# Four row groups at a time for the state inputs of the first half, another place for the second half of the final norm, x loads ahead of stores, and a scheduler with other costs

## The chip, the cores and the metric

The kernel runs on all 8 cores of one Trainium2 chip. Each core handles one prompt of 2048 positions and 16 of the 128 sample positions, with its own copy of the stream of weights; no core waits for another. The metric is the device time of the slowest core in microseconds.

## The reference, cut to what matters

```python
# one layer of four; a final RMSNorm follows the last
h = rmsnorm(x, norm1_g)
z = h @ w_in                                  # [B_c | C_c | v_c | u_ssm | gate_conv | gate_ssm]
ya = zb * conv3_causal(zc * zv)               # 512 channels
ys = S5(zu)                                   # h_t = Abar h_{t-1} + Bbar u_t ; y = Re(C h) + D u
gy = gelu(ys); ys = gy * sigmoid(gy @ w_glu + b_glu)
m = sigmoid(ga) * (ya @ w_branch[:512]) + sigmoid(gs) * (ys @ w_branch[512:])
x = x + m @ w_out
x = x + (silu(h2 @ w_gate) * (h2 @ w_up)) @ w_down,   h2 = rmsnorm(x, norm2_g)
```

The S5 state has 32 groups of 64 complex states; each group is fed by 16 channels and read by 16 channels.

## The kernel before, in words

Activations stand transposed: a partition is a channel, a column is a position. A core's positions are done in two halves of 1024 columns, each through all four layers; the second half takes the 16 sample columns along. The first half is cut into two blocks of 512 columns, the second into 384, 384 and 272. X holds the residual in f32, H the normed input in bf16, R sixteen tiles of intermediate results. All weights come by POOL's DMA queue into RING, six slots that are refilled in the order of use.

Everything is recorded as operations with reads and writes, and `Sched.finalize` (L134) makes of them one fixed instruction order per engine: a list scheduler that plays the program with a cost for each operation, always takes the ready operation that was recorded first, and guesses for a DMA a latency of 1900 ns (and 230 bytes per ns for large ones). The engines then follow that order strictly, whatever the true times are; an operation that waits holds all that stand behind it on its engine.

One layer's mixer goes: `zu` projection into R's tiles 8 to 11 (u); then for each f of four blocks of 128 channels:

- `stage_b` (L835): u times WBF gives the input of the states, for eight time steps s in a chunk. A state input contracts 32 channels only, so a matmul uses a quarter of the array's rows (a row group rg, at `tile_position=(32*rg, 0)`). Row groups 0 and 2 run beside each other, and then 1 and 3: two passes of 32 matmuls, into PSUM banks 0 and 1, where two row groups share a bank.
- `conv_proj` and `conv_rest`: the convolution branch, with projections into banks 4 to 7 (the first one into 2 and 3).
- `stage_a`: u times KF, the causal kernel within a chunk, into banks 2 and 3, in 12 matmuls of up to 512 columns.
- `scan` on VectorE: rotates the state inputs (two products of 128x1024 read from banks 0 and 1), runs the recurrence with TENSOR_TENSOR_SCAN, rotates back and writes HBF, the state before each chunk.
- `stage_d`: HBF times CAF is added to banks 2 and 3 (64 matmuls, four column groups beside each other); Gelu then moves them to R.

After the loop come the gates (`gg` units), the GLU (the first R,RING matmuls of a layer), the merge, `wout_and_norm` and `ffn`.

WBF, CAF, TW and KF are made anew for each layer by `prep_g`, mostly on VectorE, in the shade of the layer before; for layer 0 there is no such shade, and it runs at the start of the program, behind `params` (which makes AB from lam and sends a transposed copy through DRAM, `chd`). `sample_loads` fetches the sample states (SST, SCV) of a layer in the second half and casts them (SSTB).

At the end of the first half, `norm_block` with `half == 0` makes the final norm of two blocks: per tile kt one SCALAR_TENSOR_TENSOR into a free slot of SCR (ten slots), a store of it to yp, and the load of the second half's x into the columns of X that are read by then. The second half's first block was normed earlier from copies (HX); its blocks of 384 and 272 columns need these loads, and the block of 272 also `xs`, the sample columns. All loads and stores stand in SP's DMA queue in the scheduler's order.

## Time and profile before

| | |
|---|---|
| median of 3 runs (lowest to highest) | 3977.66 us (3686.79 to 4197.6) |
| the profiled execution | 3685.78 us |
| its span on the slowest core, core 5 | 3684.0 us |
| TensorE busy | 3531.0 us, 96% |
| VectorE / ScalarE busy | 1969.2 us / 1194.1 us |
| chain that ended last | TensorE 90%, DMA 3% |
| moved by DMA | 279.5 MB, mean 76 GB/s |

A row of a timeline gives start and length in us, engine, line, operation, tiles, shapes and count, and in brackets the idle time of the engine before it and what ended that. Most operations are recorded by helpers, so all matmuls have L401, all ScalarE operations L405 and most VectorE operations L412 or L418; the tiles tell them apart. `ps<-H,RING` is a projection of 8 tiles of H with weights from RING, `ps<-R,WBF` a state input, `ps<-HBF,CAF` the read-out of states, `ps<-R,KF` the causal kernel, `ps<-H,ONESB` the sum of squares of a norm.

### The profile page before, as it was taken

Reading aid. Unit: us, or ns where it says so; the run is one execution under the profiler, and the core shown is the slowest. Engines: PE = TensorE matmul, PEld = TensorE weight load, DVE = VectorE, ACT = ScalarE, POOL = GpSimd, SP = SyncE. Lnnn points to the kernel's source line nnn. Section 1 sums busy time; section 2 is a strip of 40 time slices with the busy share of each in tenths; the row PEclk is TensorE's granted clock in tenths of the full one; section 3 lists DMA queues with packets and bytes.
Section 4 is the critical chain, followed back from the end, with each engine's and each line's share of the span. In section 5 each row is a group of like instructions: output and inputs, shape, how many; then the busy total and the mean of one; then the engine's idle time right before and its main releaser. Section 6 shows DMA issues by size and latency. Waiting matters only on the chain.

```text
span 3684.0 us, 65802 instructions; the slowest of 8 cores (3677.5 to 3684.0 us)
## 1 busy us (share of the span) xinstructions
PE 3531.0 (96%) x23936; PEld 1970.0 (53%) x23936; DVE 1969.2 (53%) x3510; ACT 1194.1 (32%) x2263; POOL 274.5 (7%) x531
## 2 busy tenths in 40 slices
PE   4799999999999999999979999999999999999998
PEld 1444444444444444444446666666666666666665
DVE  5847337472555627365355572655627456374323
ACT  4424223341334323242233332334323342233212
POOL 1000000000000000000000000000000000000000
PEclk9899999999999999999989999999999999999999
DMA  5244444344444434354454343344434444333343
GB/s 115 49 75 70 78 71 78 69 75 70 75 78 81 75 64 72 71 99 76 74 130 78 69 83 65 64 88 73 75 64 70 82 74 77 58 73 70 68 79 80
DMA packets 99530, 279.51 MB, mean 76 GB/s; under 512 B 14352, under 2 KB 25488, under 8 KB 99216
## 3 DMA queue, kind: packets, MB, share of 16 engines
q0 software_dynamic: 72576, 243.30, 38.7%
q1 hardware_dynamic: 26640, 32.00, 2.8%
q8 instruction: 200, 3.28, 0.4%
q14 instruction: 114, 0.93, 0.1%
HBM read 508.55 MB, written 9.98 MB: 141 GB/s over the span
## 4 chain that ended last, share of the span: by engine, by line
PE 90%; DMA 3%; issue 2%; DVE 2%; ACT 2%; SPq 1%; DVEq 0%; ACTq 0%
PE ps L401 90%; DMA PRS<-chd 1%; ACT SCR L405 1%; DVE R L412 1%; DMA X<-xp 1%; DMA GS<-cst 0%; SPq L390 0%; ACT L405 0%; ACT R L405 0%; DMA R<-xp 0%; SPq L384 0%; DVE PRS L412 0%; DMA CIN<-xp 0%; DVE SCR L418 0%; DVE H L418 0%
## 5 line engine op out<-in xcount | busy, mean ns | idle before, releaser
L401 PE MATMUL ps<-H,RING 128*128 128x512 bf16 (+2 forms) x12160 | 2184.0, 339 | 49.9 <-ACT SCR L405 17.6
L401 PEld LDWEIGHTS ps<-H,RING 128*128 128x128 bf16 x12160 | 1181.1, 98 | 991.0 <-issue 83.3
L401 PE MATMUL ps<-R,RING 128*128 128x512 bf16 (+2 forms) x6400 | 1184.2, 338 | 4.9 <-ACT SCR L405 3.2
L405 ACT ACTIVATE SCR<-ps 128x384 f32<-128x384 f32 (+2 forms) x824 | 419.8, 514 | 1580.4 <-PE ps L401 1508.0
L401 PEld LDWEIGHTS ps<-R,RING 128*128 128x128 bf16 x6400 | 621.5, 98 | 495.4 <-issue 15.5
L412 DVE TENSOR_TENSOR R<-SCR,ps 128x272 bf16<-128x272 f32 (+2 forms) x520 | 296.2, 582 | 602.9 <-PE ps L401 563.6
L452 POOL DMA_DIRECT2D RING<-wseq x504 | 266.2, 528 | 3365.7 <-PE ps L401 3241.1
L412 DVE TENSOR_TENSOR X<-X,ps 128x512 f32<-128x512 f32 (+2 forms) x480 | 280.2, 584 | 406.3 <-PE ps L401 403.5
L412 DVE TENSOR_TENSOR SCR<-SCR,ps 128x512 f32<-128x512 f32 (+2 forms) x304 | 173.9, 581 | 261.2 <-PE ps L401 228.6
L405 ACT ACTIVATE H<-X 128x512 bf16<-128x512 f32 (+2 forms) x352 | 189.0, 543 | 287.1 <-DVE X L412 273.6
L412 DVE TENSOR_TENSOR PRS<-PRS 128x256 f32<-128x256 f32 (+2 forms) x391 | 194.0, 505 | 81.5 <-DMA PRS<-chd 56.9
L418 DVE SCALAR_TENSOR_TENSOR H<-X,PT,SCR 128x512 bf16<-128x512 f32 (+2 forms) x312 | 182.3, 644 | 25.5 <-ACT SCR L405 25.4
L401 PE MATMUL ps<-H,ONESB 128*128 128x384 bf16 (+2 forms) x360 | 117.0, 351 | 55.4 <-ACT H L405 53.5
L405 ACT ACT_TABLE_LOAD x67 | 86.0, 1283 | 138.7 <-PE ps L401 85.4
L405 ACT ACTIVATE R<-ps 128x512 bf16<-128x512 f32 (+5 forms) x164 | 79.1, 544 | 80.1 <-PE ps L401 79.8
L405 ACT ACTIVATE WBF<-PRS,MG 128x512 bf16<-128x512 f32 x128 | 92.1, 719 | 36.8 <-DVE PRS L412 32.2
L412 DVE TENSOR_TENSOR CIN<-ps,SCR 128x512 f32<-128x512 f32 (+2 forms) x80 | 46.7, 584 | 103.7 <-PE ps L401 103.7
L405 ACT ACTIVATE CAF<-PRS 64x512 bf16<-64x512 f32 x112 | 70.4, 629 | 97.8 <-DVE PRS L412 92.7
L412 DVE TENSOR_TENSOR R<-SCR 128x384 bf16<-128x384 f32 (+2 forms) x152 | 89.0, 586 | 14.0 <-DVE SCR L412 1.4
L401 PEld LDWEIGHTS ps<-H,ONESB 128*128 128x128 bf16 x360 | 34.3, 98 | 102.5 <-issue 83.7
L401 PE MATMUL ps<-R,WBF 32*128 32x128 bf16 (+1 forms) x2176 | 74.6, 217 | 14.7 <-DVE PRS L412 8.4
L412 DVE TENSOR_TENSOR PRS<-TW 128x16 f32<-128x16 f32 (+6 forms) x196 | 84.6, 460 | 7.6 <-issue 0.2
(90 smaller groups left out, 1266.6 us busy)
## 6 DMA issues: line engine op xcount, KB each, us to landing
RING<-wseq POOLq DMA_DIRECT2D x376, 512.0 KB, 6.1
RING<-wseq POOLq DMA_DIRECT2D x64, 384.0 KB, 4.8
RING<-wseq POOLq DMA_DIRECT2D x64, 320.0 KB, 4.1
X<-xp SPq DMA_DIRECT2D x8, 512.0 KB
PRS<-chd SPq DMA_DIRECT2D x32, 128.0 KB
yp<-SCR SPq DMA_DIRECT2D x16, 256.0 KB, 10.3
yp<-SCR SPq DMA_DIRECT2D x16, 192.0 KB, 2.0
GS<-bst SPq DMA_DIRECT2D x8, 256.0 KB
```

Source lines behind the costliest of these rows:

```text
L401: return S.op("pe", lambda e: e.matmul(out, lhsT=lhsT, rhs=rhs, start=start, stop=stop, **kw), reads=reads, writes=writes, mode=pmode(lhsT ...
L405: return S.op("act", lambda e: e.activation(out=out, in_=in_, func=func, **kw), reads=reads, writes=writes, cost=180.0 + 0.83 * numel(out) ...
L412: return vop(lambda e: e.tensor_tensor(out=out, in0=a, in1=b, op=op), out, reads, writes, bias)
L418: return vop(lambda e: e.scalar_tensor_tensor(out=out, in0=a, scalar=s, in1=b, op0=op0, op1=op1), out, reads, writes, bias, 1.1)
L452: S.op("pool", lambda e: e.dma_start(out=RING[:, slot, 0:n], in_=wseq[l, :, o:o + n]), writes=[("w", slot)], deps=deps, dma_sem=f"w{slot}" ...
```

## The change

Four things are changed.

1. The scheduler's costs: 3500 ns of latency for a DMA, 260 bytes per ns for those above 100 KB, and other costs for matmuls with a tile position. This alone moves instructions on all engines.
2. Extra dependencies: the negation of `stc` in `prep_g` waits for AB; three operations of `sample_loads` wait for FFN0, which is written by the second result of the next FFN.
3. The final norm's second block is written to R instead of SCR; all its stores, and those of the first block, stand behind the x loads. `xs` is loaded at the program's start and copied by ScalarE.
4. In the first half (`four`), `stage_b4` runs all four row groups beside each other into banks 0 to 3, 256 columns of each; `stage_y` does the work of `stage_a` and `stage_d` in the other 256 columns of the same banks, with 20 KF matmuls of up to 256 columns, one block of channels later than the scan.

```diff
-                if o.nbytes > 400000:
-                    pipe = max(pipe, end) + o.nbytes / 230.0
+                if o.nbytes > 100000:
+                    pipe = max(pipe, end) + o.nbytes / 260.0
                     end = pipe
-                end += 1900.0
+                end += 3500.0
...
-        cost = max(26.0, n * 0.23) if "tile_position" in kw else max(36.0, n / 2.4 + 1.0)
+        cost = max(7.0, n * (0.216 if two else 0.108)) if "tile_position" in kw else max(36.0, n / 2.4 + 1.0)
...
-        ts(stc[:, 1, :], stc[:, 1, :], -1.0, None, ALU.mult, ALU.bypass, kC + ["FFN0"], kC)
+        ts(stc[:, 1, :], stc[:, 1, :], -1.0, None, ALU.mult, ALU.bypass, kC + ["FFN0", "AB"], kC)
...
-        act(SSTB[:], SST[:], AF.Copy, ["SST"], ["SSTB"])
+        act(SSTB[:], SST[:], AF.Copy, ["SST", "FFN0"], ["SSTB"])
...
+            if half == 0 and c0:
+                ov, ok = R[:, kt, :].bitcast(F32), gk("R", kt, 0, NCOL)
+            else:
                 o = scr()
...
+            stt(ov[:, 0:n], xv, pcol(gname, gidx0 + kt), SCR[:, i, 0:n], ALU.mult, ALU.mult,
+                xk[kt][1] + ["PT"] + sk(i), ok + (["FGY"] if kt == 7 else []))
...
+                outs.append((kt, ov, ok))
                 if c0 == 0:
                     load(X[:, kt, 0:512], xp[1, :, kt, 384:896], xseg(kt, 0, 512))
                 else:
                     load(X[:, kt, 512:640], xp[1, :, kt, 896:1024], xseg(kt, 512, 128))
+                continue
...
+        for kt, ov, ok in outs:
+            store(yp[0, :, kt, c0:c0 + n], ov[:, 0:n], ok + ["FGY"])
...
+        def stage_b4(f):
+            S.group()
+            for s in range(T):
+                m = T - 1 - s
+                for ri in range(2):
+                    for rg in range(4):
+                        h = slice(32 * rg, 32 * rg + 32)
+                        mm(PS[:, rg, 128 * ri:128 * ri + 128], WBF[h, m, ri, f, :], R[h, UT + f, s * 128:(s + 1) * 128],
+                           s == 0 and ri == 0, s == T - 1, ["WBF", ("R", UT + f, s)], [("ps", rg)],
+                           tile_position=(32 * rg, 0), skip_group_check=True)
+            S.endgroup()
...
+        def stage_y(f):
+            hb = f % 2
+            for b in range(4):
+                S.group()
+                for tau in range(T):
+                    j0 = max(2 * b, tau)
+                    if j0 > 2 * b + 1:
+                        continue
+                    nn = (2 * b + 2 - j0) * 128
+                    mm(PS[:, b, 256 + (j0 - 2 * b) * 128:512], KF[:, f, tau, :], R[:, UT + f, (j0 - tau) * 128:(j0 - tau) * 128 + nn],
+                       tau == 0, False, [("KF", f)] + gk("R", UT + f, (j0 - tau) * 128, nn), [("ps", b)], skip_group_check=True)
+                S.endgroup()
+            for b in range(4):
+                ...
+            for bi in range(2):
+                act(R[:, YS + f, 512 * bi:512 * bi + 512].rearrange("p (b c) -> p b c", b=2), PS[:, 2 * bi:2 * bi + 2, 256:512], AF.Gelu,
+                    [("ps", 2 * bi), ("ps", 2 * bi + 1)], gk("R", YS + f, 512 * bi, 512))
...
-            stage_b(f)
+            (stage_b4 if four else stage_b)(f)
...
-            stage_a(f)
+            if not four:
+                stage_a(f)
             scan(f)
-            stage_d(f)
+            if not four:
+                stage_d(f)
+            elif f:
+                stage_y(f - 1)
             conv_rest(wbz, f)
...
+        if four:
+            stage_y(3)
...
+    load(X[:, :, 1024:1040], xs[:, :, :], [("X", kt, 5) for kt in range(8)])
...
-            load(X[:, :, 640:656], xs[:, :, :], [("X", kt, 3) for kt in range(8)])
+            act(X[:, :, 640:656], X[:, :, 1024:1040], AF.Copy, [("X", kt, 5) for kt in range(8)], [("X", kt, 3) for kt in range(8)])
...
-                load(X[:, kt, 656:1040], xp[1, :, kt, 0:384], xseg(kt, 656, 384))
+                load(X[:, kt, 656:1040], xp[1, :, kt, 0:384], xseg(kt, 656, 384), reads=gk("H", 7, *blocks(1)[2]))
```

**The start of the program.** On VectorE, the first operations of `params` (PRS, nine SCALAR_TENSOR_TENSORs) and the negation of the loaded `stc` (GS), before (-) and now (+):

```order
 L501 TENSOR_REDUCE MG<-IDF 128x2
 L412 TENSOR_TENSOR PRS<-PRS 128x64 x2
-L418 SCALAR_TENSOR_TENSOR PRS<-PRS 128x64 x4
-L415 TENSOR_SCALAR GS<-GS 128x256
-L418 SCALAR_TENSOR_TENSOR PRS<-PRS 128x64 x5
+L418 SCALAR_TENSOR_TENSOR PRS<-PRS 128x64 x9
 L415 TENSOR_SCALAR PRS<-PRS 128x64
```

The negation no longer stands within `params`; it now follows the copy of the transposed AB (SST<-ps). On TensorE at the same place, the sums of squares of the first two norms (ONESB; eight belong to a block), the transposes of AB (IDF) and the first projections, before:

```order
L401 MATMUL ps<-H,ONESB 128x512 x12
L553 MATMUL ps<-IDF,PRS 64x128 x4
L401 MATMUL ps<-H,ONESB 128x512 x2
L401 MATMUL ps<-H,RING 128x512 x16
L401 MATMUL ps<-H,ONESB 128x512
L401 MATMUL ps<-H,RING 128x512 x4
L401 MATMUL ps<-H,ONESB 128x512
L401 MATMUL ps<-H,RING 128x512 x116
L401 MATMUL ps<-R,WBF 128x128 x128
```

And now:

```order
L401 MATMUL ps<-H,ONESB 128x512 x14
L553 MATMUL ps<-IDF,PRS 64x128 x4
L401 MATMUL ps<-H,RING 128x512 x16
L401 MATMUL ps<-H,ONESB 128x512
L401 MATMUL ps<-H,RING 128x512 x4
L401 MATMUL ps<-H,ONESB 128x512
L401 MATMUL ps<-H,RING 128x512 x100
L401 MATMUL ps<-CAF,BXB 32x256 x24
L401 MATMUL ps<-H,RING 128x512 x8
L401 MATMUL ps<-CAF,BXB 32x256 x8
L401 MATMUL ps<-R,WBF 128x128 x64
```

Two more sums of squares stand ahead of the transposes, and the making of KF (CAF,BXB) stands ahead of the first state inputs instead of behind the second ones. On VectorE the powers of C (R<-R,AB and R<-R) and the table TW are now done ahead of the last power of B, not behind it.

**The last mixer of the first half.** On ScalarE, before: the cast of the sample states (SSTB) stands between the last copies of the scan (HBF<-HC) and the evictions of the gates (SCR<-ps):

```order
L405 ACTIVATE SCR<-ps 128x512 x2
L405 ACTIVATE R<-ps 128x512 x2
L405 ACTIVATE HBF<-HC 128x8
L405 ACTIVATE SSTB<-SST 128x512
L405 ACTIVATE SCR<-ps 128x512 x6
L405 ACTIVATE SCR<-ps,PT 128x512 x8
```

Now it stands in the FFN behind that mixer, after the second norm (SCR<-ps,EPSC):

```order
L405 ACTIVATE SCR<-ps,EPSC 128x512
L405 ACTIVATE SCR<-SCR 128x512
L405 ACTIVATE SCR<-ps 128x512 x2
L405 ACTIVATE EPSC<-EPSC 128x1
L405 ACTIVATE SCR<-ps 128x512 x4
L405 ACTIVATE SSTB<-SST 128x512
L405 ACTIVATE CAF<-GS 64x2x16x16
```

**The switch of halves.** In SP's queue, before (the last stores and loads of the first block and the first of the second; 128x512 and 128x128 are the columns loaded into X):

```order
L384 DMA X<-xp 128x512
L390 DMA yp<-SCR 128x512
L384 DMA X<-xp 128x512
L390 DMA yp<-SCR 128x512
L384 DMA X<-xp 128x128
L390 DMA yp<-SCR 128x512
L384 DMA X<-xp 128x128
```

And now all of the first and second block:

```order
L384 DMA X<-xp 128x512 x8
L390 DMA yp<-SCR 128x512 x8
L384 DMA X<-xp 128x128 x8
L390 DMA yp<-R 128x512 x8
L384 DMA X<-xp 128x384 x8
```

Loads and stores took turns, and now eight loads, eight stores and eight loads follow each other. On VectorE the second block's products of the final norm are now written to R, the last of them behind the eight products of the second half's next norm (H<-X 128x384):

```order
L418 SCALAR_TENSOR_TENSOR SCR<-X,PT,SCR 128x512 x2
L412 TENSOR_TENSOR X<-X,ps 128x512
L418 SCALAR_TENSOR_TENSOR SCR<-X,PT,SCR 128x512 x3
L418 SCALAR_TENSOR_TENSOR R<-X,PT,SCR 128x512 x7
L418 SCALAR_TENSOR_TENSOR H<-X,PT,SCR 128x384 x8
L418 SCALAR_TENSOR_TENSOR R<-X,PT,SCR 128x512
L418 SCALAR_TENSOR_TENSOR H<-X,PT,SCR 128x272 x8
```

Before, one row of eleven SCR products stood there, followed by the two rows of H products.

## Rows read from the trace of the kernel before

**Rows 1.** The page: the span, and busy time of each engine with its share.

```profile
span 3684.0 us, 65802 instructions; the slowest of 8 cores (3677.5 to 3684.0 us)
PE 3531.0 (96%) x23936; PEld 1970.0 (53%) x23936; DVE 1969.2 (53%) x3510; ACT 1194.1 (32%) x2263; POOL 274.5 (7%) x531
```

**Rows 2.** Busy time by stretch: length, engines, granted clock, DMA share, GB/s.

```profile
0.00:131.00 131.00, 58.21 (x334) 26.95 (x336) 87.44 (x191) 50.22 (x87) 13.66 (x37) 0.83 0.38 81
1830.00:1875.00 45.00, 19.12 (x77) 7.54 (x76) 17.91 (x28) 13.67 (x31) 1.58 (x3) 0.65 0.91 241
```

**Rows 3.** TensorE's timeline in the first layer.

```profile
92.70 3.93 PE L401 MATMUL ps<-R,WBF 32*128 32x128 bf16 x64 [6.02 <-ACT WBF L405]
...
130.41 1.06 PE L401 MATMUL ps<-R,WBF 32*128 32x128 bf16 x32
...
142.59 2.11 PE L401 MATMUL ps<-R,KF 128*128 128x512 bf16 x12
144.64 1.09 PE L401 MATMUL ps<-HBF,CAF 128*32 128x128 bf16 x64
...
186.93 15.70 PE L401 MATMUL ps<-R,RING 128*128 128x512 bf16 x72
```

**Rows 4.** Timelines of VectorE and POOL's DMA queue in the first layer.

```profile
28.11 0.29 DVE L415 TENSOR_SCALAR GS<-GS 128x256 f32<-128x256 f32 x1 [15.30 <-DMA GS<-cst]
34.42 0.53 POOL L452 DMA_DIRECT2D RING<-wseq  x1 [9.37 <-DMA X<-xp]
44.43 0.68 DVE L422 COPY SST<-ps 64x512 f32<-64x512 f32 x1 [0.96 <-PE ps L553]
58.06 1.29 DVE L412 TENSOR_TENSOR PRS<-PRS 128x512 f32<-128x512 f32 x2 [7.82 <-DMA PRS<-chd]
...
170.14 0.69 DVE L412 TENSOR_TENSOR HBF<-PRS 128x512 bf16<-128x512 f32 x1
```

**Rows 5.** VectorE's groups up to 180 us: busy us, mean ns, idle before.

```profile
L412 DVE TENSOR_TENSOR PRS<-ps,TW 128x1024 f32<-128x1024 f32 x8 | 9.7, 1218 | 0.2
L412 DVE TENSOR_TENSOR R<-R,AB 128x512 f32<-128x512 f32 x14 | 9.2, 682 | 0.0
L412 DVE TENSOR_TENSOR R<-R 128x256 f32<-128x256 f32 x18 | 7.5, 416 | 0.1
L412 DVE TENSOR_TENSOR CIN<-ps,SCR 128x512 f32<-128x512 f32 x8 | 5.5, 685 | 6.0 <-PE ps L401 6.0
```

**Rows 6.** TensorE's groups over the whole span, shapes kept apart.

```profile
L401 PE MATMUL ps<-H,RING 128*128 128x512 bf16 x4864 | 1079.7, 381 | 32.2 <-DVE R L412 16.7 <-DVE H L418 6.7 <-ACT SCR L405 6.6
L401 PE MATMUL ps<-H,RING 128*128 128x272 bf16 x2432 | 315.6, 279 | 8.7 <-ACT R L405 5.2 <-ACT SCR L405 3.5
```

**Rows 7.** TensorE's timeline: state inputs of the sample columns.

```profile
1949.15 0.36 PE L401 MATMUL ps<-R,WBF 32*128 32x16 bf16 x16
```

**Rows 8.** Timelines of ScalarE and TensorE, in the last layer of the first half.

```profile
1483.82 0.63 ACT L405 ACTIVATE SSTB<-SST 128x512 bf16<-128x512 f32 x1 [6.93 <-DMA SST<-sst]
1486.49 8.08 PE L401 MATMUL ps<-H,RING 128*128 128x512 bf16 x24 [6.57 <-ACT SCR L405]
1619.68 64.05 PE L401 MATMUL ps<-H,RING 128*128 128x512 bf16 x296 [2.10 <-DVE R L412]
```

**Rows 9.** Timelines of POOL's queue, ScalarE and TensorE at the switch of halves.

```profile
1835.38 0.53 POOL L452 DMA_DIRECT2D RING<-wseq  x1 [1.85 <-PE ps L401]
1869.99 0.20 ACT L405 ACTIVATE EPSC<-EPSC 128x1 f32<-128x1 f32 x1 [8.26 <-DMA X<-xs]
1874.06 13.48 PE L401 MATMUL ps<-H,RING 128*128 128x384 bf16 x80 [0.78 <-ACT SCR L405]
```

**Rows 10.** Stretches of the switch: length, engines, granted clock, DMA share, GB/s.

```profile
1830.00:1845.00 15.00, 9.33 (x49) 4.46 (x47) 8.68 (x13) 3.83 (x7) 1.58 (x3) 0.95 0.98 176
1845.00:1860.00 15.00, 6.23 (x16) 1.79 (x16) 4.51 (x6) 4.45 (x9) 0.00 (x0) 0.50 1.00 328
```

**Rows 11.** A stretch of the mixer of the second layer, first half.

```profile
541.00:610.00 69.00, 68.07 (x777) 34.99 (x775) 58.60 (x72) 23.42 (x40) 4.22 (x8) 1.00 0.39 74
```

45 lines of the change are left out of this document (27 added, 18 removed).

## The prediction

> **What bounds the kernel now.** I read the page's totals first: TensorE is busy for 3531.0 of 3684.0 us [rows 1], so only 153 us are idle, and a change can gain in two ways alone: fewer or shorter matmuls, or less of that idle time. The busy time by stretch shows where the idle time lies. In the first 131 us TensorE works 58.2, so 72.8 us are lost there; around the switch of halves it works 19.1 of 45, so 25.9 are lost [rows 2]. One gap of 6.57 us and one of 2.10 us stand in the last layer of the first half [rows 8]. That is 107 of the 153; the remainder is the drain at the very end and gaps under 2 us, which no part of the change is about.
>
> The sum is made against the profiled execution: 3685.8 us, of which 3684.0 are the span and 1.8 lie around it. The median of the three runs shown is 3977.66, their lowest 3686.79; the profiled one agrees with the lowest, and I forecast for an execution like it.
>
> **The start.** VectorE stood still for 15.30 us in the middle of `params`, because the negation of `stc` waited for its load [rows 4]; the change moves it out of the way. What is late next is TensorE: the transposes of AB now stand behind 14 sums of squares, and the 14th needs the third x load of the second block, whose landing frees a weight load at 34.42 [rows 4]. Two squares and two sums take about 1.6 us and the transposes 2, so VectorE's copy of the result (SST) starts near 38.1 instead of 44.43: 6.3 us of the 15.3. At 58.06 VectorE waited another 7.82 us for `chd` [rows 4]; the order now puts the powers of C and the table TW there, so I take this wait as gone. Of its 6.0 us of waits for projections [rows 5] I take 3 as gone. The last scan's final write, which ended at 170.8 [rows 4], then comes at 170.8 - 6.3 - 7.8 - 3 = 154. VectorE's work itself is unchanged; the powers of C (9.2 + 7.5 us) and six operations of 1024 columns on TW (1.22 each [rows 5]), 24 us in all, only move ahead of the first state inputs.
>
> TensorE can't be earlier than VectorE there. In the order, 208 projections of 512 columns stand between the first state inputs and the GLU (1079.7 / 4864 = 0.222 us each [rows 6]: 46 us), and four blocks of state inputs, KF and read-out at about 4.4 us: 64 us in all. The first state inputs need the last power of B. From the SST copy to them it was 92.70 - 44.43 = 48.3 us [rows 3, 4]; less 7.8 and 3, plus 24, that is 38.1 + 61.5, about 98 since VectorE's operations overlap a little. So the GLU can't begin before 162; the two engines take turns and the clock is low after the idle stretch (granted 0.83 over the 131 us [rows 2]), so I take 165. It began at 186.93 [rows 3]: **22 us gained**. Bounds: 6 (only the earlier SST copy counts) and 28 (VectorE alone decides: 154, then 1.1 of read-out and 16 projections, 159).
>
> **State inputs.** Two passes of 32 take 1.06 us each [rows 3], and the read-out, 64 matmuls of the same 128 columns on four column groups, takes 1.09. Nothing in the trace runs four row groups with 128 columns, and I take the read-out's time: 1.03 us saved per block of channels. Against it stand 20 KF matmuls for 12 over the same 4608 columns. At 2.4 GHz a matmul of 272 columns would take 0.113 us and takes 0.130 (315.6 / 2432 [rows 6]), so a short one costs 0.017 over its columns; eight more, and the others shortened, cost 0.2 us on the 2.11 [rows 3]. Net 0.83 us; the four blocks of the first layer are in the 22 us already, and the other 12 give **10 us**. Bounds: 12.4 (KF costs nothing more) and a loss of 2.4 (four groups no faster than two).
>
> Here a weight load stands before every matmul, and the trace can say whether it binds: 16 state inputs with 16 columns, each with weights of 128 columns on 32 rows, take 0.36 us [rows 7], 0.022 each, last one's latency included. So loads at two row groups need at most 0.022 us, and 64 of them 1.4 us even if four groups don't overlap any further: the saving would then still be 0.7 per block. The Trainium skill speaks against the change at this place: "TensorE: Matmul & The Clock Gate", section "LDWEIGHTS (loading the stationary operand)", says that a load of 32x128 takes as long as one of 128x128, since its 128 columns decide, and gives P / 1.2 ns, 107 ns. By that figure 64 loads one after the other would take an estimated 6.8 us, and no packing would help. The trace doesn't agree, by those 0.36 us; I keep the row's price.
>
> **The last layer of the first half.** The cast of the sample states waits 6.93 us for its load, the evictions of the gates stand behind it on ScalarE, and TensorE loses 6.57 us; the 24 matmuls after the gap take 8.08 us where 24 x 0.222 = 5.3 is usual [rows 6, 8]. The cast now stands in the FFN, where six evictions lie between it and its load. **9.3 us**, bounds 0 (something else late takes its place) and 9.3. The 2.10 us at 1619.68 [rows 8] had VectorE behind a load in the same way; with 3500 ns of latency assumed, those products stand later: **2.1 us**, bounds 0 and 2.1.
>
> **The switch of halves.** The block of 272 waited for `xs` until 1869.99, and the projections went on at 1874.06 [rows 9]. The transfers decide: from 1830 to 1845 the engines move 176 GB/s (four weight loads of 0.5 MB, the last issued at 1835.38 [rows 9], are among it), then 328 GB/s [rows 10]. With the new order eight x loads (2.1 MB), eight stores (2.1 MB) and eight small loads (0.5 MB) follow each other. By 1845 15 x 0.176 = 2.6 MB are moved, 0.5 MB of them ours; the other 4.2 MB take 12.8 us at 328 GB/s, about 1857.5. The first eight x loads are there at about 1850, and the block of 384 is normed meanwhile. What is late next is the last small load: its product in R writes FGY, so it waits for the first eight stores, and the load waits for it. I give product, issue, landing and square 3.5 us behind 1857.5; sums, Ln and eviction then let the projections go on at 1861.5: **12.5 us gained**. Writing to R costs nothing: it takes the place of a write to SCR, and a whole u projection stands between the stores from R and the convolution that writes there next. The copy of `xs` replaces a load; loading it at the start puts 64 KB among some 10 MB. Bounds: 0 (the wait for the stores eats it) and 24 (x goes first and lands by 1850).
>
> **New waits.** In the first half the first state inputs follow the u projection directly and wait for one eviction; 0.7 us in three layers costs **2 us**. Bounds: 0 and 8.
>
> Sum: 22 + 10 + 9.3 + 2.1 + 12.5 - 2 = 53.9; 3685.8 - 53.9 = **3632 us**.
>
> **The rivals.** *The start gains little*: TensorE and VectorE wait for each other at every block, and the GLU begins at 179 (8 us gained): 3646. For it speaks that both have about 64 us of work between the first state inputs and the GLU; against it that TensorE idles 72.8 of 131 us now [rows 2].
>
> *Four row groups run no faster than two* (the change doesn't do what it says): 12 x 1.03 more, 3644. The skill's rule on weight loads would do this as a mechanism of this kernel; rows 7 speak against it, and only the step from two groups to four is untested.
>
> *Everything comes out at its far end*: 28 + 12 + 9.3 + 2.1 + 24 = 75 us, 3610, just over 2% faster. It decides from about 74 us.
>
> *Slower than before*: state inputs, scan and outputs of the first half now share banks 0 to 3. State inputs of one block wait for the Gelu of two blocks before, this for its KF and read-out, and these for the scan's two products of 1.22 us [rows 5]; a chain of 1.1 + 2.4 + 3.4 + 1.1 = 8 us, which 40 to 48 projections (9 to 11 us) cover in the order. If VectorE lags, TensorE waits in each of 16 blocks. It decides from 54 / 16 = 3.4 us per block; at 5 us the time is 3632 + 80 = 3712. Against it: VectorE is busy 58.6 of 69 us in such a mixer, TensorE 68.1 [rows 11], so 14.7 against 17 us per block, and TensorE falls only to 16.
>
> **How the numbers follow.** The forecast has 0.62, the start that gains little 0.14, the state inputs 0.05, the far end 0.16, the slower case 0.03. The range of 3608 to 3662 takes in the two middling rivals together (3658) and the far end. About 2% is what a measurement of this kernel can tell from no change; the line is at 3612. Nearly all of the far end lies beyond it, with a little of the forecast's own lower side: 0.18 faster by more than 2%, 0.79 within, 0.03 slower.
>
> **What would show it.** The profile after should have the GLU's first R,RING matmuls near 165; no VectorE wait for `cst` in `params`, and the transposes behind 34 us; state inputs as one row of 64 at 1.1 us; KF rows of 20 near 2.3; no gap before the GLU of the first half's last layer; and the idle time at the switch shorter by about 12 us. I am wrong if the start's idle time stays above 60 us, if rows of state inputs take over 1.5 us, or if TensorE shows waits of several us per block of channels in layers 2 to 4.

## The result, and the profile after

Four runs of the changed kernel took 3638.31 to 3640.22 us. The ratio to the kernel before is 0.9868 (95% interval 0.9844 to 0.9892), so it is faster, by 1.3%. Against the profiled execution of before (3685.78) the profiled one of after (3640.22) gained 45.6 us; forecast were 53.9 us and 3632, with a range of 3608 to 3662.

The page of after, to be read beside [rows 1]: the span, and busy time of each engine.

```profile
span 3638.4 us, 66044 instructions; the slowest of 8 cores (3629.3 to 3638.4 us)
PE 3509.8 (96%) x24064; PEld 1966.0 (54%) x24064; DVE 1967.4 (54%) x3510; ACT 1213.6 (33%) x2278; POOL 275.6 (8%) x531
```

TensorE is busy 21 us less and idle 129 in place of 153 us. The busy time by stretch (columns as in [rows 2]), at the start and at the switch of halves, which now lies 42.5 us earlier:

```profile
0.00:131.00 131.00, 64.31 (x384) 26.33 (x385) 92.89 (x200) 58.09 (x108) 14.23 (x38) 0.86 0.45 90
1787.50:1832.50 45.00, 27.98 (x124) 11.95 (x122) 20.26 (x32) 17.69 (x39) 2.12 (x4) 0.78 0.78 194
```

At the start 66.7 us are still lost, where 72.8 were; at the switch 17.0, where 25.9 were.

The prediction had named a start that loses more than 60 us as a sign of being wrong, and this sign is there.

The cores end up to 9 us apart, and most of the chance in it sits in the first 50 us: in the profiled execution of after the first GLU begins between 169.0 and 175.1 on the eight cores, but counted from VectorE's second norm (the H row at 49.31 below) it comes 124.7 to 126.1 us later on all of them. In the profiled executions of e5 and e8 below, two cores ran at a lower granted clock than the rest. So I compare kernels by the median over the eight cores of four stretches, read from each core's timeline of TensorE: up to the GLU of the first layer (the first R,RING row), on to the GLU of the fourth, on to the restart of the projections behind the switch, on to the end.

| us, median of 8 cores | before | after | gained | forecast |
|---|---|---|---|---|
| start to the first GLU | 186.4 | 172.1 | 14.4 | 22 |
| to the GLU of the fourth layer | 1306.2 | 1288.8 | 17.4 | 10 - 2 + 9.3 = 17.3 |
| to the restart | 379.7 | 367.2 | 12.5 | 2.1 + 12.5 = 14.6 |
| to the end | 1807.7 | 1805.9 | 1.8 | 0 |

The second line came as forecast, the third 2 us short, and the start nearly 8 us short. That is about the whole of the miss, since the last line gained what the third one lacks. TensorE's timeline there, core 6, answering to [rows 3]:

```profile
99.33 1.04 PE L401 MATMUL ps<-CAF,BXB 128*32 128x256 bf16 x16 [28.57 <-ACT CAF L405]
102.73 0.62 PE L401 MATMUL ps<-CAF,BXB 128*32 128x256 bf16 x8 [2.36 <-ACT KF L405]
106.94 1.07 PE L401 MATMUL ps<-R,WBF 32*128 32x128 bf16 x64
...
131.17 2.13 PE L401 MATMUL ps<-R,KF 128*128 128x256 bf16 x20
133.23 1.09 PE L401 MATMUL ps<-HBF,CAF 128*32 128x128 bf16 x64
...
175.14 15.70 PE L401 MATMUL ps<-R,RING 128*128 128x512 bf16 x72
```

One gap of 28.57 us stands where four of 6 to 15 stood before, that of 6.02 us in [rows 3] and these:

```profile
60.94 12.66 PE L401 MATMUL ps<-H,RING 128*128 128x512 bf16 x48 [6.68 <-DVE H L418]
...
105.05 3.93 PE L401 MATMUL ps<-R,WBF 32*128 32x128 bf16 x64 [8.42 <-DVE PRS L412]
123.62 6.86 PE L401 MATMUL ps<-H,RING 128*128 128x512 bf16 x24 [14.64 <-DVE R L412]
```

The row of 64 state inputs is there at 1.07 us, that of 20 KF matmuls at 2.13. VectorE's timeline of the same core, answering to [rows 4]:

```profile
39.20 0.68 DVE L422 COPY SST<-ps 64x512 f32<-64x512 f32 x1 [10.23 <-PE ps L553]
49.31 5.39 DVE L418 SCALAR_TENSOR_TENSOR H<-X,PT,SCR 128x512 bf16<-128x512 f32 x8 [3.59 <-ACT SCR L405]
...
108.14 1.23 DVE L412 TENSOR_TENSOR PRS<-ps,TW 128x1024 f32<-128x1024 f32 x1 [4.82 <-PE ps L401]
...
131.51 0.69 DVE L412 TENSOR_TENSOR CIN<-ps,SCR 128x512 f32<-128x512 f32 x1 [2.64 <-PE ps L401]
```

The waits for `cst` (15.30) and `chd` (7.82) are gone. In their place VectorE waits for the second norm and, behind the start of the first state inputs, for their results. The second norm begins at 46.7 us in the median, where it began at 59.4: 12.8 of the 14.4 us that the start gained lie ahead of it.

At the switch, ScalarE, VectorE and TensorE, answering to [rows 9]:

```profile
1826.28 0.75 DVE L418 SCALAR_TENSOR_TENSOR R<-X,PT,SCR 128x512 f32<-128x512 f32 x1 [0.58 <-DMA yp<-SCR]
1827.13 0.31 ACT L405 ACTIVATE X<-X 128x128 f32<-128x128 f32 x1 [5.92 <-DVE R L418]
1831.60 8.62 PE L401 MATMUL ps<-H,RING 128*128 128x384 bf16 x41 [0.78 <-ACT SCR L405]
```

The last product in R waits for the first block's stores, and the copy of `xs` for that product, since both touch the same columns of X.

### The profile page after: what moved, and what is told of

It reads as the page before. It is cut to its first block, busy times and chain, and to the rows that moved or that the text cites. A ratio compares the mean times of both kernels' runs of the same rounds, so it can differ in the third digit from the quotient of the medians.

```text
span 3638.4 us, 66044 instructions; the slowest of 8 cores (3629.3 to 3638.4 us)
## 1 busy us (share of the span) xinstructions
PE 3509.8 (96%) x24064; PEld 1966.0 (54%) x24064; DVE 1967.4 (54%) x3510; ACT 1213.6 (33%) x2278; POOL 275.6 (8%) x531
## 4 chain that ended last, share of the span: by engine, by line
PE 93%; issue 2%; ACT 2%; DVE 1%; DMA 1%; SPq 0%; DVEq 0%; ACTq 0%
PE ps L401 93%; DMA X<-xp 1%; ACT L405 1%; ACT SCR L405 1%; DVE PRS L412 0%; DMA yp<-SCR 0%; DVE H L418 0%; ACT R L405 0%; DVE R L412 0%; SPq L390 0%; DVE X L412 0%; DVE SCR L418 0%; ACT H L405 0%; ACT KF L405 0%; SPq L384 0%
## 5 line engine op out<-in xcount | busy, mean ns | idle before, releaser
L401 PE MATMUL ps<-H,RING 128*128 128x512 bf16 (+2 forms) x12160 | 2181.1, 339 | 25.7 <-ACT SCR L405 11.8
L412 DVE TENSOR_TENSOR R<-SCR,ps 128x272 bf16<-128x272 f32 (+2 forms) x520 | 296.4, 582 | 623.0 <-PE ps L401 574.6
L412 DVE TENSOR_TENSOR X<-X,ps 128x512 f32<-128x512 f32 (+2 forms) x480 | 280.3, 584 | 398.7 <-PE ps L401 395.8
L412 DVE TENSOR_TENSOR SCR<-SCR,ps 128x512 f32<-128x512 f32 (+2 forms) x304 | 173.6, 581 | 260.0 <-PE ps L401 228.7
L412 DVE TENSOR_TENSOR PRS<-PRS 128x256 f32<-128x256 f32 (+2 forms) x391 | 193.9, 505 | 31.8 <-DMA PRS<-chd 8.4
L401 PE MATMUL ps<-H,ONESB 128*128 128x384 bf16 (+2 forms) x360 | 116.1, 350 | 47.8 <-ACT H L405 36.8
L412 DVE TENSOR_TENSOR R<-R,SCR 128x512 bf16<-128x512 bf16 (+2 forms) x80 | 45.7, 587 | 94.6 <-ACT SCR L405 94.0
L412 DVE TENSOR_TENSOR R<-SCR 128x384 bf16<-128x384 f32 (+2 forms) x152 | 89.0, 585 | 13.0 <-DVE SCR L412 0.5
L412 DVE TENSOR_TENSOR CIN<-ps,SCR 128x512 f32<-128x512 f32 (+2 forms) x80 | 46.8, 585 | 88.1 <-PE ps L401 88.1
L412 DVE TENSOR_TENSOR PRS<-ps,TW 128x1024 f32<-128x1024 f32 x64 | 76.1, 1219 | 30.7 <-PE ps L401 28.8
L412 DVE TENSOR_TENSOR PRS<-TW 128x16 f32<-128x16 f32 (+6 forms) x196 | 84.9, 460 | 9.0 <-DVE TW L412 0.5
```

The source lines that it names most:

```text
L401: return S.op("pe", lambda e: e.matmul(out, lhsT=lhsT, rhs=rhs, start=start, stop=stop, **kw), reads=reads, writes=writes, mode=pmode(lhsT ...
L412: return vop(lambda e: e.tensor_tensor(out=out, in0=a, in1=b, op=op), out, reads, writes, bias)
```

## The experiments

The medians of the stretches for all kernels; "time" is the lowest of a kernel's runs, "span" the median over its cores.

| us | time | span | first GLU | to GLU 4 | to restart | to end |
|---|---|---|---|---|---|---|
| before | 3684.56 | 3680.7 | 186.4 | 1306.2 | 379.7 | 1807.7 |
| after | 3638.31 | 3634.0 | 172.1 | 1288.8 | 367.2 | 1805.9 |
| e1 two row groups | 3648.15 | 3641.1 | 171.4 | 1296.2 | 366.5 | 1806.2 |
| e2 before, AB | 3682.26 | 3672.4 | 178.2 | 1306.5 | 378.9 | 1808.4 |
| e3 before, DMA numbers | 3652.98 | 3649.2 | 162.3 | 1297.8 | 379.3 | 1809.5 |
| e4 old final norm | 3647.87 | 3641.4 | 169.5 | 1289.1 | 378.6 | 1805.3 |
| e5 xs later | 3650.91 | 3631.8 | 170.2 | 1289.4 | 366.7 | 1805.6 |
| e6 e3, KF in banks 6, 7 | 3660.13 | 3653.9 | 170.1 | 1297.7 | 378.9 | 1807.9 |
| e7 KF in upper halves | 3635.36 | 3628.2 | 167.9 | 1289.2 | 366.9 | 1804.6 |
| e8 old DMA numbers | 3673.88 | 3658.4 | 187.7 | 1289.1 | 369.4 | 1809.5 |
| e9 3072 small pieces | 3637.07 | 3632.2 | 171.8 | 1289.1 | 366.2 | 1805.2 |
| e10 FGY apart | 3638.54 | 3632.8 | 170.0 | 1288.7 | 369.2 | 1804.2 |
| e11 x ahead of all stores | 3629.06 | 3624.2 | 168.9 | 1288.8 | 362.9 | 1803.2 |
| e12 e5, e7 and e11 | 3627.35 | 3622.5 | 165.4 | 1289.6 | 362.7 | 1804.1 |
| e13 powers of C later | 3666.68 | 3662.4 | 201.1 | 1289.1 | 366.5 | 1804.6 |
| e14 no wait for FFN0 | 3639.24 | 3632.8 | 171.1 | 1288.7 | 366.7 | 1805.5 |

After, e9, e10, e11 and e14 have the same order at the start on every compute engine, and their first GLU lies at 168.9 to 172.1: that is the chance in this column, and a difference under 3 us in it is none.

### Parts taken out, or put in alone

**e1: two row groups.** `four = False` in place of `four = half == 0`.

> The changed kernel with two row groups at a time in both halves (state inputs into banks 0 and 1, KF and read-out in banks 2 and 3, as before); all else is changed. Theory A, four groups give their arithmetic: in the trace after the change 64 state inputs take 1.07 us in one row where two rows of 1.06 stood, and 20 KF matmuls 2.13 where 12 took 2.11, so 1.03 us per block are lost again in the 12 blocks of layers 2 to 4 (12.4), less three waits of 0.84 us that stand before the first state inputs of these layers (2.5): 9.9 us slower than the changed kernel, about 3649. In the first layer nothing, since VectorE sets the pace there: the GLU stays near 175. Theory B, the four groups also carried the start: the GLU comes 4 us later and the whole is 14 us slower, 3654. Theory C, sharing the banks costs as much as the packing gives: no difference, 3640.

Measured: 3648.15, and 1296.2 in place of 1288.8 us between the GLUs, 7.4 more; the other stretches don't move beyond chance. That is nearest to theory A: the four groups are worth 7.4 us net in the medians, all of them in layers 2 to 4, though it had given 9.9.

**e2: the AB wait alone, in the kernel before.**

```diff
-        ts(stc[:, 1, :], ..., kC + ["FFN0"], kC)
+        ts(stc[:, 1, :], ..., kC + ["FFN0", "AB"], kC)
```

> The kernel before with one word added: the negation of stc waits for AB. Theory A, VectorE's stall of 15.3 us in params shrinks to the wait for the third x load and the rest is carried to the end of the first layer: the copy SST at 38 to 40 in place of 44.43, the GLU 5 us earlier (about 182), the whole 5 us faster, about 3681. Theory B, the time comes back as another wait of VectorE (for chd, or for the second norm) before the first state inputs: these stay near 92 and the whole is within 2 us of 3686.

Measured: first GLU 8.2 us earlier, span 8.3 less, though the time only by 2 (its slowest core ended 8 us behind the median). More than theory A gave, and the copy SST came at 28.3 in the median and not at 38 to 40: in this order the transposes don't stand behind the third x load. Of the 15.3 us of stall 8 arrived at the GLU; 5.3 came back as other waits of VectorE ahead of the first state inputs (17.6 us in all, before 12.3). In the changed kernel the same word moves nothing: with the new DMA numbers the order of all five engines is the same with it and without it.

**e3: the scheduler's two DMA numbers alone, in the kernel before.**

```diff
-                if o.nbytes > 400000:
-                    pipe = max(pipe, end) + o.nbytes / 230.0
+                if o.nbytes > 100000:
+                    pipe = max(pipe, end) + o.nbytes / 260.0
-                end += 1900.0
+                end += 3500.0
```

> The kernel before with the scheduler's two numbers for DMA alone: 3500 ns of latency, and 260 bytes per ns for loads above 100 KB. Theory A, what later guesses bring is instructions standing behind later loads: the gap of 2.10 us on TensorE in the last FFN of the first half goes, the second half is 3 us shorter (it was 1809.9 us from the restart of the projections to the end, and is 1806.8 in the changed kernel), and VectorE's 7.82 us for chd at the start shrink; 5 to 11 us faster, 3675 to 3681. Theory B, the order without the other parts does nothing: 3686 within 2 us, and the 3 us of the second half come from elsewhere.

Measured: 3652.98, 31.6 us faster, three times what theory A gave. 24.1 us of it are at the start, and 8.4 between the GLUs. At the start the first state inputs begin later than before, at 104.4 us in the median in place of 92.0, but 168 projections and the making of KF stand ahead of them, where 136 projections stood, and from them to the GLU it takes 57.7 us in place of 94.4: the long wait for VectorE now has more work ahead of it. Between the GLUs, the cast of the sample states went behind its load by the numbers alone, where it stood at 1483.82 behind a wait of 6.93 [rows 8]. ScalarE in e3, core 6:

```profile
1470.04 0.62 ACT L405 ACTIVATE SSTB<-SST 128x512 bf16<-128x512 f32 x1
```

Its first GLU comes 10 us before that of the whole change. So some other part of the change costs time at the start; the next section looks for it. Which of the two numbers does the work was not run. To the restart e3 is no faster than before although the gap of 2.10 us [rows 8] is gone: the block of 272 waits that much longer for its loads (TensorE stands 14.10 us there in e3 and 11.56 before).

**e4: the final norm as before**, in SCR, each store beside its load, `xs` loaded at the switch.

```diff
-            if half == 0 and c0:
-                ov, ok = R[:, kt, :].bitcast(F32), gk("R", kt, 0, NCOL)
...
-        for kt, ov, ok in outs:
-            store(yp[0, :, kt, c0:c0 + n], ov[:, 0:n], ok + ["FGY"])
...
-            act(X[:, :, 640:656], X[:, :, 1024:1040], AF.Copy, ...)
+            load(X[:, :, 640:656], xs[:, :, :], ...)
```

> The changed kernel with the third part undone: both blocks of the final norm in SCR, each tile's store beside its x load, xs loaded at the switch. Theory A, the order of stores and x loads and the free slots were worth 10.5 us at the switch (from the GLU of the fourth layer to the restart of the projections it was 379.65 us before and 367.03 after, of which the gap of 2.10 makes part): 10 us slower than the changed kernel, about 3650, with the square of the block of 272 waiting 8 us more. Theory B, the scheduler's costs alone put the loads ahead and R and xs add nothing: within 2 us of 3640.

Measured: 3647.87, and 378.6 in place of 367.2 to the restart. Theory A: the third part is worth 11.4 us at the switch. The numbers alone have no share in it (e3); beside the edits they have 2.2 us (e8). ScalarE in e4, core 1, stands longer than in [rows 9]:

```profile
1837.00 0.20 ACT L405 ACTIVATE EPSC<-EPSC 128x1 f32<-128x1 f32 x1 [12.54 <-DMA X<-xs]
```

**e8: the old DMA numbers in the changed kernel** (the diff of e3 the other way round).

> The changed kernel with the scheduler's DMA numbers of before (1900 ns, 230 bytes per ns above 400 KB). Theory A, numbers and edits repair the same places (in the kernel before the numbers alone were worth 31.6 us, 9.7 of them at the cast of the sample states, which the wait for FFN0 moves as well): here only the start and the 2 to 3 us of gaps and of the second half are lost, GLU at 180 to 184, whole 8 to 14 us slower, 3648 to 3654. Theory B, what they bring adds up: 32 us slower, 3671.

Measured: between the theories. The first GLU is at 187.7, so with the old numbers all the edits together gain nothing at the start, though one of them alone gained 8 in e2: what the parts bring doesn't add up. To the restart 2.2 us are lost, behind it 3.6; the median span is 24.4 us longer. Between the GLUs nothing is lost: the wait for FFN0 keeps the cast behind its load without the new numbers.

**e14: no waits for FFN0 in `sample_loads`**, with the new numbers.

> The changed kernel without the three waits for FFN0 in the loading of the sample states; the scheduler's numbers stay. Theory A, the numbers alone keep the cast behind its load (in the run with the numbers alone it stood at 1470.0 without a wait): no gap on TensorE before the GLU of the fourth layer, which stays 1289 us behind the first GLU in the median, whole within 2 us of 3640. Theory B, the cast waits again: 5 to 9 us more between these two, whole 3645 to 3649.

Measured: 3639.24, 1288.7 between the GLUs. Theory A. Waits and numbers each remove the 9.3 us alone.

### Where the start was lost again

**e6: e3, with KF of the first layer made in banks 6 and 7**, as the change does.

```diff
-            b = 2 + f % 2 if PF["first"] else 7
+            b = 6 + f % 2 if PF["first"] else 7
```

> The kernel before with the two DMA numbers (the run at 3653, GLU at 166.12) and one further change: KF of the first layer is made in banks 6 and 7 in place of 2 and 3. Theory A, banks 6 and 7 are two of the four that the projections use, so that 112 projections instead of 144 stand ahead of the making of KF while TensorE waits for VectorE anyway, and the other 32 (32 x 0.222 = 7 us) follow behind: GLU 5 to 7 us later, at 171 to 173, whole 3658 to 3660. Theory B, VectorE alone sets the pace: the GLU stays within 2 us of 166, whole 3653.

Measured: first GLU at 170.1 in place of 162.3, median span 4.7 longer, time 7 longer. Theory A. TensorE in e3 (core 0) and then in e6 (core 3), from the making of KF over the first state inputs to the GLU:

```profile
90.51 1.04 PE L401 MATMUL ps<-CAF,BXB 128*32 128x256 bf16 x16 [23.36 <-ACT CAF L405]
93.34 3.57 PE L401 MATMUL ps<-H,RING 128*128 128x512 bf16 x8 [1.78 <-DVE R L412]
...
104.63 1.06 PE L401 MATMUL ps<-R,WBF 32*128 32x128 bf16 x32
...
162.36 15.74 PE L401 MATMUL ps<-R,RING 128*128 128x512 bf16 x72 [1.67 <-ACT R L405]
```

```profile
94.02 1.04 PE L401 MATMUL ps<-CAF,BXB 128*32 128x256 bf16 x16 [28.55 <-ACT CAF L405]
96.84 3.31 PE L401 MATMUL ps<-H,RING 128*128 128x512 bf16 x8 [1.77 <-DVE R L412]
...
106.94 1.07 PE L401 MATMUL ps<-R,WBF 32*128 32x128 bf16 x32 [0.73 <-ACT WBF L405]
...
170.58 15.70 PE L401 MATMUL ps<-R,RING 128*128 128x512 bf16 x72
```

The wait for CAF is 5.2 us longer, since 24 projections that filled it (112 in place of 136 stand ahead of KF) now follow it: from KF to the GLU it takes 76.6 in place of 71.9 us. 24 by 0.222 us are 5.3, which is both differences within 0.7 us. (The expectation had said 32, and 144 ahead: it counted the 8 that stand between the two halves of KF.) Of the 7.8 us in the medians 4.9 lie behind the second norm; the other 3 are in when x landed, and are chance as far as can be seen: up to there the order of the two kernels is the same.

**e7: KF in the upper halves of banks 0 to 3**, behind the first scan's reads, in the changed kernel.

```diff
-            b = 6 + f % 2 if PF["first"] else 7
+            b, u = (f, 256) if PF["first"] else (7, 0)
...
-            if PF["first"]:
-                pf_finish()
-                PF["first"] = False
             if not four:
                 stage_a(f)
             scan(f)
+            if PF["first"]:
+                pf_finish()
+                PF["first"] = False
```

It stands behind the scan because copies of KF by ScalarE would otherwise meet VectorE's reads in the same bank. The Trainium skill ("PSUM — Partial Sum Buffer", section "PSUM bank collisions raise a hardware error") says that the chip doesn't arbitrate there; no run here shows it.

> The changed kernel with KF of the first layer made in the upper halves of banks 0 to 3, behind the first scan's reads of their lower halves, in place of banks 6 and 7 ahead of the first state inputs. 160 projections stand ahead of the first state inputs in place of 128. Theory A, the banks cost what the four groups and the order had gained: state inputs at 104 in place of 106.94, the GLU 7 to 9 us earlier, at 166 to 168, whole 3631 to 3633. Theory B, VectorE alone sets the pace: only its wait of 4.82 us for the first state inputs shrinks, by about 3, GLU 172, whole 3637.

Measured: 3635.36, first GLU at 167.9, median span 5.8 less. TensorE, core 7:

```profile
97.74 7.48 PE L401 MATMUL ps<-H,RING 128*128 128x512 bf16 x24 [28.29 <-DVE R L412]
105.15 1.07 PE L401 MATMUL ps<-R,WBF 32*128 32x128 bf16 x64
...
109.87 1.06 PE L401 MATMUL ps<-CAF,BXB 128*32 128x256 bf16 x32
```

The GLU comes some 3 us earlier, half of what theory A gave. Counted from the second norm, which leaves aside when x landed, it comes 121.0 to 123.2 us later on the eight cores of e7, and 123.2 to 126.3 on those of after, e9, e10, e11 and e14; the medians are 1.6 to 3.6 us apart. The wait is as long as before, now for `R L412`, VectorE's product of the projections' results, which frees their PSUM banks and here starts at 96.92, and 24 projections still follow it. So the place of KF counts here too, for less than in e6.

**e13: the powers of C behind the last copy into WBF.**

```diff
-        ts(stc[:, 1, :], ..., kC + ["FFN0", "AB"], kC)
+        ts(stc[:, 1, :], ..., kC + ["FFN0", "AB"] + (["WBF"] if first else []), kC)
```

> The changed kernel with the powers of C (17 us of VectorE) behind the last copy into WBF, so that the first state inputs no longer wait for them; the scheduler's numbers stay. Theory A, VectorE's total work sets the GLU, so that what is moved behind the first scan delays KF and the later scans by as much: with the old numbers the state inputs began at 82.6 in the median and the GLU still came at 187.7; here state inputs near 90, the GLU at 178 to 188 in place of 169 to 172, whole 6 to 15 us slower. Theory B, the powers of C fill the waits of VectorE for TensorE behind the first state inputs (4.82, 2.64 and four under 0.7 us, 9 in all): GLU at 163 to 167, whole 3631 to 3636.

Measured: first GLU at 201.1, span 28 us longer, beyond theory A. TensorE, core 1:

```profile
92.38 1.90 PE L401 MATMUL ps<-R,WBF 32*128 32x128 bf16 x64 [16.32 <-ACT WBF L405]
97.24 1.89 PE L401 MATMUL ps<-R,WBF 32*128 32x128 bf16 x64 [2.96 <-DVE PRS L412]
129.09 1.05 PE L401 MATMUL ps<-CAF,BXB 128*32 128x256 bf16 x16 [29.96 <-ACT CAF L405]
...
199.80 5.56 PE L401 MATMUL ps<-R,RING 128*128 128x512 bf16 x25
```

The first state inputs come 10 us earlier, and then TensorE stands 29.96 us for CAF. An early first step is worth nothing here: the KF that the read-out needs is late instead. e8, at 187.7, has the same trait.

**e5 and e9: `xs` at the start.** e5 loads it in the second layer; e9 adds 3072 more pieces of 64 bytes at the start.

```diff
-    load(X[:, :, 1024:1040], xs[:, :, :], ...)
+        if idx == 1:
+            load(X[:, :, 1024:1040], xs[:, :, :], ..., reads=["FFN0"])
```

```diff
     load(X[:, :, 1024:1040], xs[:, :, :], ...)
+    S.op("sp", lambda e: e.dma_start(out=SNEW..., in_=xp[0, :, :, 0:96]...[:, :, :, 0:16]), writes=["SNEW"], dma_sem="lx0", cost=60.0)
```

> The changed kernel with the load of xs moved from the start into the first half's second layer (behind its first FFN); the copy at the switch stays. Theory A, its 1024 pieces of 64 bytes hold up the x loads: the eight products of the second norm (H) began at 49.31 us in the changed kernel and 47.84 in the run with two groups, both with xs at the start, and at 44.69 and 44.89 in the two runs without; they go back to about 45, the GLU from 175.14 to about 171.5, and the whole is 3.5 us faster, 3636. Theory B, x lands a few us earlier or later from run to run: H stays between 45 and 49 by chance and the whole is within 1 us of 3640.

> The changed kernel with a further load of 3072 pieces of 64 bytes (192 KB, into a tile that is not used before the second half) beside that of xs at the start, which has 1024 such pieces; the order on all other engines is that of the changed kernel. Theory A, small pieces hold up the x loads in proportion: over the eight cores the second norm's products (H) began at 46.66 us in the median in the changed kernel and at 43.23 and 43.53 in the two runs without xs at the start, 2.4 to 3.4 us for 1024 pieces, so 3072 more give 7 to 10: H at 54 to 57, the GLU at 179 to 182 in place of 172.07 in the median, the whole 7 to 10 us slower, 3647 to 3650. Theory B, x lands a few us earlier or later by chance: H stays at 45 to 49, the whole at 3640.

Measured: with four times the pieces the second norm began at 47.8 in the median, where it was 46.7, and the kernel took 3637.07. Theory B of e9: the number of small pieces costs nothing that can be measured. Over the cores of one run of e9 the second norm begins between 45.9 and 50.9. Whether `xs` at the start costs something else is less sure. In the three kernels that load it later (e4, e5, e12) the second norm begins at 43.2 to 43.5 in the median, in the kernels with it and the order of after at 44.7 to 47.8; but e3 and e6, whose order is the same up to there, lie 3 us apart as well, and e5 differs from the changed kernel at the start in more than the load (its 14th sum of squares stands behind the transposes). No gain shows at the GLU of e4 and e5 (169.5 and 170.2).

### The switch

**e10: a key of its own for each block's stores**, so that the last product in R waits for none.

```diff
-                xk[kt][1] + ["PT"] + sk(i), ok + (["FGY"] if kt == 7 else []))
+                xk[kt][1] + ["PT"] + sk(i), ok + ([("FGY", c0)] if kt == 7 else []))
```

> The changed kernel with a key of its own for each block's stores, so that the last product in R no longer waits for the first block's eight stores. Theory A, the transfers decide: the small x loads stand behind these stores in SP's queue, and the copy of xs (it began at 1827.13, behind that product) is followed at once by squares that need those loads; the projections restart 1 to 2 us earlier, whole 3638 to 3639. Theory B, the wait itself is the path: product and copy come at 1812, the squares of the block of 272 by 1820, restart 7 us earlier, whole 3633.

Measured: no gain (3638.54). To the restart it takes 369.2, 2 us more than in the kernels with the switch as in the change (366.2 to 367.2). Theory B is refuted, and ScalarE shows why (core 2):

```profile
1812.79 0.31 ACT L405 ACTIVATE X<-X 128x128 f32<-128x128 f32 x1
1824.90 0.20 ACT L405 ACTIVATE EPSC<-EPSC 128x1 f32<-128x1 f32 x1 [11.81 <-DMA X<-xp]
```

The copy is 14 us earlier, and the squares behind it wait for the small loads instead. The wait that the chain named was not what bound it.

**e11: both blocks' x loads ahead of all sixteen stores.** The small loads also get semaphores of their own, so that they don't wait for the large ones; the cut below leaves that out.

```diff
-        for kt, ov, ok in outs:
-            store(yp[0, :, kt, c0:c0 + n], ov[:, 0:n], ok + ["FGY"])
+        if half == 0 and not out_h:
+            st.setdefault("outs", []).extend((c0, n) + t for t in outs)
+            if c0:
+                for c_, m, kt, ov, ok in st["outs"]:
+                    store(yp[0, :, kt, c_:c_ + m], ov[:, 0:m], ok + [("FGY", 512)])
```

> The changed kernel with both blocks' x loads ahead of all sixteen stores, and with semaphores of their own for the small loads, so that they don't wait for the large ones. Theory A, the transfers decide and the 2.1 MB of the first block's stores are what the block of 272 waits for: at some 280 GB/s they take 7.5 us; the projections restart 6 to 8 us earlier, 1821 to 1823 in the median in place of 1828.75, whole 3632 to 3634. Theory B, the first block's norm in the second half (its large loads land until 1817) decides, restart at 1826, whole 3637.

Measured: 362.9 to the restart, 4.3 us less; time 3629.06, 9.3 less, of which some 3 us are chance at the start and 2.7 lie behind the restart. SP's queue and ScalarE, core 5:

```profile
1795.03 16.23 SPq L384 DMA_DIRECT2D X<-xp  x16
1811.31 4.92 SPq L390 DMA_DIRECT2D yp<-SCR  x8
```

```profile
1815.27 0.20 ACT L405 ACTIVATE EPSC<-EPSC 128x1 f32<-128x1 f32 x1 [4.96 <-DMA X<-xp]
1820.92 0.96 ACT L405 ACTIVATE SCR<-ps,EPSC 128x384 f32<-128x384 f32 x2 [0.40 <-PE ps L401]
```

The wait for x is 4.96 us in place of 11.81 in e10, but the block of 384 is now normed together with that of 272 and no longer ahead of it, which takes a part back. So what the small loads stood behind was the bound, as theory A says, at little more than half its price: 4.3 us for 6 to 8. The stores and the shared semaphores were taken away together; what each is worth was not run.

**e12: e5, e7 and e11 together.**

> The changed kernel with KF of the first layer in the upper halves of banks 0 to 3, xs loaded in the second layer, and x loads ahead of all stores. Theory A, start and switch are far apart and add up: 6 us from the place of KF (3635 against 3640, and 3628 against 3634 in the median of the cores), 2 to 3 from xs, 6 to 8 at the switch: 3623 to 3626. Theory B, xs was chance and the switch has another limit: 3630 to 3632.

Measured: 3627.35 (3628.07 in the median), the fastest of all: 11 us below the changed kernel. In the medians the switch holds 4.5 of them and the start 6.7, of which up to 3 may be chance. Less than theory A's sum: e7 and e11 gave less than their prices, and nothing shows that e5 adds anything.

## Why the prediction was right or wrong

**The start, 22 forecast, 14.4 in the median and 11.8 on the profiled core.** The copy SST at 38.1 was right (38.05 in the median, 39.20 on the profiled core), with some luck: in e9, e10, e11 and e14, whose order is the same there, it lies between 35.2 and 37.6. The waits for `cst` and `chd` went. The step that failed is the next: "that is 38.1 + 61.5, about 98". The first state inputs came at 104.2 in the median and 106.94 on the profiled core. From the copy to them it took 67.1 us in the median of the cores, where the sum had 59.9. VectorE's and ScalarE's last steps ahead of the state inputs, before (core 5) and after (core 6):

```profile
90.45 0.42 DVE L412 TENSOR_TENSOR PRS<-PRS 128x256 f32<-128x256 f32 x1
91.02 1.53 ACT L405 ACTIVATE WBF<-PRS,MG 128x512 bf16<-128x512 f32 x2 [2.15 <-DVE PRS L412]
```

```profile
101.99 0.42 DVE L412 TENSOR_TENSOR PRS<-PRS 128x256 f32<-128x256 f32 x1
104.87 0.72 ACT L405 ACTIVATE WBF<-PRS,MG 128x512 bf16<-128x512 f32 x1
```

Two terms were too small. The sum left VectorE 1.4 us of waits on this way (12.2 on the profiled core before, less 7.8 and 3), and 5.0 were there: 3.0 for the second norm (3.59 on the profiled core), which before had stood behind the wait for `chd` and showed none of its own, and 2.0 for projections. And from the end of the last power of B to the state inputs it took 4.4 us in place of 1.8: ScalarE's last copy into WBF ended 3.2 us behind that power, not 1.7, with copies for KF between, and TensorE came to the state inputs another 1.3 later, not 0.1, since CAF,BXB and projections now stand ahead of them. I had seen in the order that CAF,BXB stands there and gave it no price; it is the smaller of the two terms. The remaining 1.0 is an overlap that I had taken off. The 24 us of added work were right (23.4). VectorE's wait of 4.82 us comes behind the first state inputs and has no part in this. From there to the GLU I gave 67 us and it took 67.6.

More could be had, and a line of the diff that I had left out of the sum, `b = 6 + f % 2`, decides half of it: e3 without it reaches the GLU at 162.3, before my 165, and e6 with it at 170.1. Earlier state inputs are not how: they begin at 104.4 in e3 and at 106.5 in e6. But 168 projections stand ahead of them in e3, 136 in e6 and 128 in the changed kernel, and the way from them to the GLU is 57.7, 63.6 and 67.6 us. Of the 9.8 us between e3 and the changed kernel 5.3 lie behind the second norm, and e6 shows 4.9 for the banks alone, banks that the four row groups had taken. The other 4.6 lie ahead of the second norm (42.1 and 46.7), where 3 us are chance.

**Where it came from.** I put the start down to moved instructions, which is right, but spread it over edits. The sum gave 6.3 us to the negation that waits for AB, and with the new numbers that word changes nothing in the order. e8 and e3 show that the start hangs on the two DMA numbers: without them the edits together gain nothing there. Of the 45.6 us the numbers alone are worth 31.6. The new costs for matmuls with a tile position were not run by themselves; in e8 they count among the edits.

**State inputs, 10 forecast less 2 for waits; 7.4 in e1 for the net.** Right. Four groups take 1.07 us where two passes took 2 x 1.06 [rows 3], so a weight load and a matmul take 1.07 / 64 = 0.017 us. The Trainium skill ("TensorE: Matmul & The Clock Gate", section "LDWEIGHTS (loading the stationary operand)") gives 107 ns for one such load; that figure does not bind here, as [rows 7] had it. KF in 20 matmuls costs 0.02 us more and not 0.2, so the saving is 12.4 us. Three waits of 0.84 us stand before the first state inputs of layers 2 to 4, 2.5 us where 2 were forecast, and others came with them that the sum did not have, four of 0.83 us for X among them:

```profile
514.00 1.02 PE L401 MATMUL ps<-H,RING 128*128 128x512 bf16 x4 [0.83 <-DVE X L412]
...
1389.11 1.07 PE L401 MATMUL ps<-R,WBF 32*128 32x128 bf16 x64 [0.84 <-ACT R L405]
```

Between the GLUs TensorE waits 8.1 us in all on the profiled core, where it waited 3.1 before beside the 6.57 of the cast; neither e1 nor e3 has the waits for X. 12.4 less these 5.0 is 7.4, so the forecast's net of 8 came by a saving and by waits that were both larger than their terms.

**The cast, 9.3.** Right in size: in e3 8.4 us go. Wrong in cause, in part: the numbers do it alone (e3, e14), and the waits for FFN0 do it alone (e8). Measured one by one, the cast's 8.4 and the groups' 7.4 make 15.8 of the 17.4 us between the GLUs, so that the 17.3 of the forecast was met to 0.1 is luck.

**The gap of 2.10 and the switch, 14.6 together; 12.5 measured.** The restart was forecast 12.5 us earlier by the transfers alone, with 3.5 us for the last small load behind the stores. That is the chain that the trace shows (product 1826.28, copy 1827.13, squares 1827.64, restart 1831.60), and e10 and e11 bear out that what the small loads stand behind binds it. That the 2.10 us would arrive at the restart as well was wrong: in e3 the gap is gone and the loads take it back.

**The second half, 0 forecast, 1.8 measured.** Kernels with the numbers or the edits alone take 1807.9 to 1809.5 us there, those with both 1803.2 to 1806.2. The order of many instructions differs, and which of them counts stays open.

**The rivals.** "The start gains little" came half true, by another mechanism than its own. It was not TensorE and VectorE waiting for each other at every block (behind the first scan VectorE's longest wait is 2.64 us), but state inputs that began late, and projections put behind the long wait. Four row groups no faster than two is refuted by e1. So are the shared banks: the longest wait of TensorE in the mixers of layers 2 to 4 is 1.23 us on the profiled core. The far end was not reached, though e12 shows that 3627 could be.

## What to carry to other kernels

Where a scheduler lays down a fixed order, its guess of a DMA's latency can be worth more than the edits around it; a change of such numbers is to be forecast by what stands ahead of each long wait, counted in instructions before and after. A long wait for one engine is worth what other work can be put ahead of it: banks that this work needs must not be given to something that itself waits. When a wait in the chain is removed, the next condition of the same instruction has to be priced first; in e10 it bound just as late.

## What was not expected of the hardware

3072 additional transfers of 64 bytes, among some 10 MB of loads, moved the landing of x by no more than it moves by itself between cores and runs (45.9 to 50.9 us on the eight cores of that run). And 20 matmuls of up to 256 columns took 2.13 us where 12 of up to 512 took 2.11, over the same 4608 columns: the shorter matmuls cost 0.02 us in all.
